# Row statistics spread over partitions by TensorE instead of through DRAM, in a hybrid convolution and attention step

**Profile.** How to read it: one execution, slowest core, us unless ns; L and a number is a source line. 1 busy time by engine, 2 the same in 40 slices (tenths; PEclk the granted TensorE clock), 3 DMA queues, 4 the chain that set the end, 5 groups by cost and what they waited for, 6 DMA issues and landing times.

```text
span 2087.7 us, 56859 instructions; the slowest of 8 cores (2054.8 to 2087.7 us)
## 1 busy us (share of the span) xinstructions
PE 1806.7 (87%) x20303; PEld 1049.3 (50%) x20456; DVE 1006.4 (48%) x1999; ACT 1027.4 (49%) x2366; POOL 459.5 (22%) x716
## 2 busy tenths in 40 slices
PE   1369995888799999999999879989879999999995
PEld 1235552454465556655654435544435555555542
DVE  0231113665365666665764421118636666666635
ACT  1443332465466556665654323325646666666631
POOL 2001103321122333232320011024212222222300
PEclk9779997988899999999899889999889999999898
DMA  9748777610613332232231158653032222221413
GB/s 183 148 84 173 156 163 119 95 26 6 105 29 54 70 59 41 42 70 50 55 62 16 19 110 168 140 104 82 9 53 47 48 48 49 48 46 29 79 26 121
DMA packets 108350, 158.19 MB, mean 76 GB/s; under 512 B 23596, under 2 KB 85164, under 8 KB 105388
## 3 DMA queue, kind: packets, MB, share of 16 engines
q0 software_dynamic: 27744, 81.51, 24.1%
q1 hardware_dynamic: 80332, 73.03, 14.9%
HBM read 200.76 MB, written 22.99 MB: 107 GB/s over the span
## 4 chain that ended last, share of the span: by engine, by line
PE 73%; DMA 11%; ACT 6%; issue 5%; DVE 3%; POOL 1%; ACTq 0%; SPq 0%; DVEq 0%; POOLq 0%
PE PS L693 22%; PE PS L858 8%; PE PS L779 7%; PE PS L740 6%; PE PS L877 5%; PE PS L814 5%; PE PS L794 4%; DMA TR<-rs 4%; PE PS L838 4%; PE PS L849 3%; PE PS L886 3%; DMA X<-x 2%; PE PS L847 2%; DMA ADAW<-ada_w 2%; ACT P L1025 1%
## 5 line engine op out<-in xcount | busy, mean ns | idle before, releaser
L1162 DVE TENSOR_REDUCE ST<-PS 128x1 f32<-128x896 f32 (+2 forms) x424 | 368.6, 870 | 326.4 <-PE PS L849 252.4
L1320 POOL TENSOR_TENSOR ST<-ST,POWS 128x1 f32<-128x1 f32 x424 | 230.8, 545 | 711.2 <-ACT P L1025 707.2
L1025 ACT ACTIVATE P<-PS,ST 128x896 bf16<-128x896 f32 (+2 forms) x424 | 351.6, 829 | 10.7 <-DVE ST L1162 8.6
L1014 ACT ACTIVATE OS<-PS,ST 128x64 bf16<-128x64 f32 x424 | 133.5, 315 | 201.2 <-PE PS L877 171.9
L1171 DVE COPY PT<-PS 128x896 bf16<-128x896 bf16 (+2 forms) x424 | 214.8, 507 | 26.1 <-PE PS L877 23.3
L858 PE MATMUL PS<-IDB,P 128*128 128x128 bf16 x2264 | 204.4, 224 | 1.5 <-ACT P L1025 1.3
L693 PE MATMUL PS<-HS,CAB 128*128 128x512 bf16 (+2 forms) x867 | 169.2, 351 | 35.7 <-ACT HS L920 31.9
L858 PEld LDWEIGHTS PS<-IDB,P 128*128 128x128 bf16 x2264 | 128.9, 98 | 123.4 <-issue 111.4
L693 PEld LDWEIGHTS PS<-HS,CAB 128*128 128x128 bf16 x896 | 86.6, 101 | 112.8 <-issue 54.7
L913 ACT ACTIVATE SQ<-X 128x512 bf16<-128x512 f32 (+3 forms) x168 | 91.1, 564 | 85.4 <-DMA X<-x 41.8
L1074 DVE SCALAR_TENSOR_TENSOR T<-X,AMOD,TR 128x512 f32<-128x512 f32 (+3 forms) x144 | 96.5, 702 | 67.7 <-DMA TR<-rs 67.5
(11 more groups left out here) (124 smaller groups left out, 2950.1 us busy)
## 6 DMA issues: line engine op xcount, KB each, us to landing
ADAW<-ada_w POOLq DMA_DIRECT2D x40, 512.0 KB, 7.1
U<-us SPq DMA_DIRECT2D x128, 135.0 KB, 4.2
NWP<-nwp POOLq DMA_DIRECT2D x16, 768.0 KB, 12.5
U<-up SPq DMA_DIRECT2D x64, 138.8 KB, 4.1
CAB<-cab POOLq DMA_DIRECT2D x16, 512.0 KB, 7.3
TM<-tm POOLq DMA_DIRECT2D x16, 480.0 KB, 10.1
U<-us SPq DMA_DIRECT2D x64, 75.0 KB, 4.4
ADA<-ada_w POOLq DMA_DIRECT2D x8, 512.0 KB, 23.6
```

The costliest lines, as they stand in the source:

```text
L1014: act.activation(out=OS[k % 4][:], in_=bank(6)[:, 0:64], func=AF.Copy, scale=ST[k % 8][:, 3:4]).then_inc(*mark("onorm", l, n, u))
L1025: act.activation(out=PB[k % 3][:, 0:nk], in_=PS[k % 2][:, lo:lo + nk], func=AF.Exp, bias=ST[k % 8][:, 1:2], scale=1.0, accum_out=ST[k % 8] ...
L1162: dve.tensor_reduce(out=ST[k % 8][:, 1:2], in_=PS[k % 2][:, lo:lo + key_count(unit)], axis=AX.X, op=ALU.max, negate=True).then_inc(*mark(" ...
L1320: pool.tensor_tensor(out=ST[k % 8][:, 3:4], in0=ST[k % 8][:, 2:3], in1=POWS[:, 0:1], op=ALU.pow).then_inc(*mark("inv", l, n, u))
```

**Starting point.**

| what | value |
|---|---|
| median, lowest, highest of 3 runs | 2097.33, 2081.95, 2099.97 us |
| profiled execution, its own time | 2088.75 us |
| its span on the slowest core | 2087.7 us |
| spans of the 8 cores | 2054.8 to 2087.7 us |
| mean granted TensorE clock of the cores | 0.925 to 0.935 |
| TensorE busy | 1806.7 us, 87% |
| VectorE, ScalarE, GpSimd busy | 1006.4, 1027.4, 459.5 us |
| chain that ended last | PE 73%, DMA 11%, ACT 6%, issue 5%, DVE 3%, POOL 1% |
| of it, DMA TR<-rs | 4% |

**Reference program.**

```python
def modulate(x, g, shift, scale):
    return rms_norm(x, g) * (1 + scale[:, None]) + shift[:, None]

def conv_branch(h, w_in, dw_w, dw_b, ln_g, ln_b, w_out):
    a, b, z = jnp.split(h @ w_in, 3, axis=-1)
    u = a * jax.nn.sigmoid(b)
    u = depthwise_conv31(u, dw_w) + dw_b
    u = layer_norm(u, ln_g, ln_b)
    u = jax.nn.silu(u) * jax.nn.silu(z)
    return u @ w_out

for i in range(DEPTH):                 # for the prompt and for the sample
    shift, scale, gate = ada_params(c, ada_w[i], ada_b[i])
    h = modulate(x, norm_g[i], shift, scale)
    out = conv_branch(h, ...) if i % 2 == 0 else (attention(h, ...) * silu(z)) @ na_w_out[i // 2]
    x = x + gate[:, None] * out
y = rms_norm(x, final_g)
```

**Patch.** Row statistics of all five tiles of the first norm, of the prompt tile of every norm and of the final norm are spread by TensorE from `RST` into a PSUM bank, which VectorE's scaling reads directly (`rspread`). The second gate tile's layer-norm statistics are spread like the first's. The statistics of the first norm are reordered among its projections, the identity's load is issued first, and the four modulation blocks inside the first tile of the convolution's phase B are left out there, so that they come in the second tile and later.

```diff
@@ -100,6 +100,11 @@
         out.append([(2, None)])
     out.append([(4, b) for b in range(4)])
     return out
+
+
+def spread_norm(l, ti):
+
+    return l in (0, DEPTH) or ti == 4
 
 
 def work_order():
@@ -196,7 +201,6 @@
         if conv:
             for ti in tl:
                 add(("lnstat", l, ti))
-            add(("lnread", l, tl[1]))
             add(("lnfill", l, tl[0]))
             add(("wo", l, 0))
             add(("wo", l, 1))
@@ -207,10 +211,14 @@
             for s in range(NCH + late):
                 if ti is not None and s < NCH:
                     add(("z", l, ti, s))
-                    if conv and i == 0 and s == 0:
-                        add(("spread", l, ti))
+                    if conv and i == 0 and s in (0, 2):
+                        add(("spread", l, tl[s // 2]))
+                    if conv and i == 0 and s == 3:
+                        add(("lnfill", l, tl[1]))
+                    if i >= 2 and s == 0 and l + 1 == DEPTH:
+                        add(("rspread", DEPTH, tl[i - 2]))
                     gates.append(("gate", l, ti, s))
-                    if i < 2 and conv and s % 2 == 1:
+                    if i == 1 and conv and s % 2 == 1:
                         ada_step()
                 if len(gates) > 1 or ti is None or s >= NCH:
                     order.extend(gates[:1])
@@ -219,6 +227,8 @@
                 if i > 0 and m >= 0:
                     prev = tl[i - 1]
                     add(("out", l, prev, m))
+                    if ti is None and m == 0 and l + 1 == DEPTH:
+                        add(("rspread", DEPTH, tl[i - 2]))
                     if m >= 2:
                         order.extend(stat(l + 1, prev, m - 2))
                     if left:
@@ -235,6 +245,8 @@
                 add(("cab", l + 1, 0))
             if ti == tl[-1] and l == 1:
                 add(("cab", l + 1, 1))
+        if l + 1 == DEPTH:
+            add(("rspread", DEPTH, tl[-1]))
         return left
 
     def proj(l, n):
@@ -262,7 +274,9 @@
                 add(("ph", l, item, 1))
             add(item)
 
-        for it in own[:3]:
+        whole(own[0])
+        add(("rspread", l, 4))
+        for it in own[1:3]:
             whole(it)
         order.extend(tail)
         for it in own[3:] + prompt:
@@ -341,15 +355,16 @@
         add(("adasum", 0, b))
     add(("amod", 0))
     before = {k: mods(0, ti) for k, ti in enumerate(tl)}
-    before[0] = stats(1) + before[0]
-    behind = {0: stats(2, 3), 1: stats(4)}
+    before[0] = [("rspread", 0, 0)] + before[0]
+    behind = {0: stats(1) + [("rspread", 0, 1)] + stats(2), 1: [("rspread", 0, 2)] + stats(3),
+              2: [("rspread", 0, 3)] + stats(4), 3: [("rspread", 0, 4)]}
     for l in range(DEPTH):
         if l % 2 == 0:
             conv_a(l, before, behind)
         else:
             na_a(l, left)
         left = phase_b(l)
-        before, behind = {2: left}, {}
+        before, behind = {2: left}, {0: [("rspread", l + 1, 4)]}
     order.extend(left)
     return order
 
@@ -385,8 +400,10 @@
             plan[it] = [take(6, "ln_var", l, tiles(l + 1)[-1])] if it[2:] == (0, tiles(l)[0]) else [(6, None)]
         elif what == "z":
             plan[it] = [turn((0, 1, 2), "zgate", *key)]
+        elif what == "rspread":
+            plan[it] = [take(4 + tiles(0).index(it[2]) % 2 if l == 0 else 6, "scaled", *key, NCH - 1)]
         elif what == "spread":
-            plan[it] = [take(b, "lnb_fill", *key) for b in (3, 4)]
+            plan[it] = [take(b, "lnb_fill", *key) for b in ((3, 4) if it[2] == tiles(l + 1)[0] else (5, 7))]
         elif what == "out":
             plan[it] = [turn((3, 4, 5), "x", *key)]
         elif what in ("q", "k", "v"):
@@ -444,7 +461,7 @@
             plan[it] = [take("k_out", *key)]
         elif what == "v" and it[3] == len(v_quads(it[1])) - 1:
             plan[it] = [take("v_out", *key)]
-        elif what == "rstd":
+        elif what == "rstd" and not spread_norm(*key):
             l, ti = key
             t, tr_at = tr_at % NTR, tr_at + 1
             tr_plan[key] = (t, tr_freed.get(t))
@@ -753,6 +770,16 @@
                                             start=(n == 0 and x == 0 and y == 0 and j == 0),
                                             stop=(n == NCH - 1 and ti == 4 and y == 1 and j == 3), skip_group_check=True)
                     ins.then_inc(*mark("lsum", l, n, ti))
+                elif what == "rspread":
+                    _, l, ti = it
+                    q = width(l, ti) // 4
+                    w.wait_ge(*need("idf"))
+                    w.wait_ge(*need("rst", l, ti))
+                    b = open_bank(it)
+                    for j in range(4):
+                        ins = pe.matmul(bank(b)[:, j:4 * q:4], lhsT=RST[0:q, j:j + 1].to_broadcast([q, 128]), rhs=IDF[0:q, 0:q],
+                                        start=(j == 0), stop=(j == 3), skip_group_check=True)
+                    ins.then_inc(*mark("rspread_ps", l, ti))
                 elif what == "spread":
                     _, l, ti = it
                     q, x = width(l + 1, ti) // 4, tiles(l + 1).index(ti)
@@ -1069,10 +1096,15 @@
                         w.wait_ge(*need("x_in%d" % ti))
                     else:
                         w.wait_ge(*need("x", l - 1, ti, c))
-                    w.wait_ge(*need("tr_in%d" % tr_slot[(l, ti)][0], l, ti))
+                    if spread_norm(l, ti):
+                        w.wait_ge(*need("rspread_ps", l, ti))
+                        rstd = bank(plan[("rspread", l, ti)][0][0], nt)
+                    else:
+                        w.wait_ge(*need("tr_in%d" % tr_slot[(l, ti)][0], l, ti))
+                        rstd = TR[tr_slot[(l, ti)][0]][:, :nt]
                     t = open_temp(it)
                     dve.scalar_tensor_tensor(out=t[:, :nt], in0=XT[ti][:, c, 0:nt], scalar=(AMOD[:, l, ti // 4, c:c + 1] if l < DEPTH else PV[:, 4, c:c + 1]),
-                                             in1=TR[tr_slot[(l, ti)][0]][:, :nt], op0=ALU.mult, op1=ALU.mult).then_inc(*mark("scaled", l, ti, c))
+                                             in1=rstd, op0=ALU.mult, op1=ALU.mult).then_inc(*mark("scaled", l, ti, c))
                 elif what == "ab":
                     _, l, n, ti = it
                     nt = width(l, ti)
@@ -1110,10 +1142,10 @@
                                              op1=ALU.subtract).then_inc(*mark("ln_var", l, ti))
                 elif what == "lnfill":
                     _, l, ti = it
-                    nt = width(l + 1, ti)
+                    nt, x = width(l + 1, ti), tiles(l + 1).index(ti)
                     w.wait_ge(*need("spread_ps", l, ti))
                     for y in range(2):
-                        ins = dve.tensor_copy(out=LNB[0][:, y * nt:y * nt + nt], in_=bank(plan[("spread", l, ti)][y][0], nt))
+                        ins = dve.tensor_copy(out=LNB[x][:, y * nt:y * nt + nt], in_=bank(plan[("spread", l, ti)][y][0], nt))
                     ins.then_inc(*mark("lnb_fill", l, ti))
                 elif what == "z" and l % 2 == 0:
                     _, l, ti, n = it
@@ -1261,7 +1293,7 @@
                     nt = width(l + 1, ti)
                     x = tiles(l + 1).index(ti) % 2
                     t, emptied = temps[it][0]
-                    if ti == tiles(l + 1)[0]:
+                    if ti in tiles(l + 1)[:2]:
                         w.wait_ge(*need("lnb_fill", l, ti))
                     else:
                         w.wait_ge(*need("lnb_in%d" % x, l, ti))
@@ -1279,7 +1311,7 @@
                     w.wait_ge(*need("cmp", l, ti))
                     k = stat_order.index((l, ti))
                     if k >= 1:
-                        w.wait_ge(*need("rs_out", *stat_order[k - 1]))
+                        w.wait_ge(*need("rspread_ps" if spread_norm(*stat_order[k - 1]) else "rs_out", *stat_order[k - 1]))
                     pool.tensor_tensor(out=RST[0:q, :], in0=CMP[0:q, 0, :], in1=POWS[0:q, 1:5], op=ALU.pow).then_inc(*mark("rst", l, ti))
                 elif what == "nwp":
                     _, l, n = it
@@ -1323,18 +1355,18 @@
             sp, w = nc.sync, Once(nc.sync)
             ends = defaultdict(int)
 
+            sp.dma_start(out=IDF[:], in_=ident_d).then_inc(*mark("idf", by=16))
             sp.dma_start(out=CV[:], in_=cvec_d).then_inc(*mark("aux", by=16))
             sp.dma_start(out=PV[:], in_=pv_d).then_inc(*mark("aux", by=16))
             sp.dma_start(out=ADAB[:], in_=adab_d).then_inc(*mark("aux", by=16))
             sp.dma_start(out=TAPS[:], in_=taps_d[:, 0]).then_inc(*mark("aux", by=16))
             sp.dma_start(out=XT[0][:], in_=xt_d[0]).then_inc(*mark("x_in0", by=16))
-            sp.dma_start(out=IDF[:], in_=ident_d).then_inc(*mark("idf", by=16))
             for it in order:
                 what, l = it[0], it[1]
                 if what == "tapsin":
                     w.wait_ge(*need("taps", 0, NCH - 1))
```

(4 more changed lines are left out.)

**Estimate beforehand.** The prediction took TensorE to bound the kernel (87% of the span), so the change acts where it stands still. It summed 21 + 12 + 6 + 9 - 1 + 4 - 2 = 49 us, from 2097.3 to 2050 us, range 2030 to 2076.

**After the run.** Run time went down by 3.1%.

| | kernel before | changed kernel |
|---|---|---|
| median (lowest to highest), 4 runs each | 2094.03 us (2081.95 to 2099.97) | 2037.24 us (2018.35 to 2073.8) |
| profiled execution, span of its slowest core | 2087.7 us | 2017.3 us |
| spans of the 8 cores | 2054.8 to 2087.7 us | 2003.5 to 2017.3 us |
| granted clock of the cores | 0.925 to 0.935 | 0.940 to 0.946 |

The changed kernel takes 0.9692 of the time before, 95% interval 0.9642 to 0.9743.

What follows compares the result with a forecast made beforehand.

Steps and rivals of the forecast that it cites:

- The gate stage: After the first convolution: moving the modulation blocks a tile later, where TensorE waits 14.01 us, gains about 12 us.
- the price of the second gate tile's spread: Second gate tile: its two evictions cost VectorE about 2 us over both layers.
- The start: First norm's statistics: hops of 28.0 us less 2.0 for the spread and 5 for a projection block, 21 us gained.
- 28.0 us of two DMA hops: At the start, tile 1's reciprocal roots travel by DMA for 12.46 + 15.57 = 28.0 us after it lands at 54.2.
- a projection block that now runs first: At the start, one projection block of about 5 us (an estimate) stands ahead of tile 1's squares.
- The later tiles keep their serial order of spread, scaling and projection, so they keep that gain: At the start, the tiles after tile 1 keep its gain of 21 us and add little.
- Ahead of layer 1: Prompt tile's norm: TensorE's 5.81 us idle and about 2 us of clock, less 2.0 for the spread, gain 6 us.
- ahead of layer 3: Prompt tile's norm: TensorE's 8.73 us idle and about 2 us of clock, less 2.0 for the spread, gain 9 us.
- about 2 us of clock: After TensorE's idle time ahead of layers 1 and 3, its lower granted clock for some microseconds; about 2 us gained each.
- Ahead of layer 2: Prompt tile's norm: the scaling stands behind two blocks in VectorE's order, so the spread costs 1 us.
- The end: Before the last scaling VectorE waits 9.04 us; about 5 go, the other two final spreads cost 1 net: 4 gained.
- The rival: Thirteen spreads wait in TensorE's queue for GpSimd's powers, saved waits return as weight waits: 2122 us; slower had chance 0.03.

**Why the gain was larger than predicted.**

The main cause of the measured gain is that TensorE no longer waits, or waits less, for row statistics and modulation weights that came by DMA: 22 us in the gate stage of layer 0, 16 at the start, 16 in the prompt norms ahead of layers 1 and 3, 5 at the end, 59 of 65 us. The granted clock of the cores rose from 0.925-0.935 to 0.940-0.946 along with it. The busy times of TensorE (1806.7 us before, 1829.3 after) don't compare, as the trace of before lacks some matmul records (20303 of them beside 20456 weight loads). The forecast was a gain of 49 us, to 2050; measured were 64.5, to 2029.5, just past the low end of the range, 2030.

**The gate stage, forecast 12 less 2 us, measured 21.9: the step that failed is the price of the second gate tile's spread.** The prediction took the move of the modulation blocks, whose weights TensorE waited for, as a gain of 12 us, and the spread of the second gate tile's statistics as a cost of about 2 us on VectorE, with no gain. Four kernels show the stage (from the last convolution of layer 0 to the first output projection, median of 8 cores, and its step against the changed kernel):

| second gate tile's statistics | blocks in the first tile | blocks moved |
|---|---|---|
| through DRAM | 56.1 us, +21.3 | 44.7 us, +9.4 |
| spread by TensorE | 53.2 us, +18.4 | 34.6 us, 0 |

- The spread is a gain: 9.4 us on top of the moved blocks. With only these statistics sent through DRAM again, GpSimd waited 10.5 to 16.1 us for them, VectorE for GpSimd, and TensorE 9 to 12 us for a modulation row that VectorE evicts behind that work. In the kernel before, GpSimd waited at most 3.0 us, as the statistics came in while TensorE waited for the blocks' weights. Taking only the longer wait away shows the other.
- The move alone, with the statistics still through DRAM, gains 21.3 - 9.4 = 11.9 us. That is the forecast 12, but by luck: it was read from the longest single wait of one core, 14.01 us. On the eight cores the waits for these weights came to 16.6 to 22.0 us, median 18.4, and it was the second wait, which the forecast didn't have, that left 11.9 of them.
- Beside the spread the move is worth 18.4 us. About 5 of these belong to neither wait: blocks and spread use the same PSUM bank, and the spread waited 4.9 us for it where both stood in the first tile.

**The start, forecast 21 us, measured 15.6: three steps failed here too.** The reasoning was 28.0 us of two DMA hops, less 2.0 for the spread, less 5 for a projection block that now runs first, and the later tiles were to keep that gain. Tile 1's projection did come 20.2 us earlier, but two of the steps were wrong by about as much in opposite directions.

- The block cost 0.7 us and not 5. Tile 1 of x was taken to land at 54.2 us as before, but without the first norm's trips through DRAM its load took 40.6 to 42.8 us from issue and not 46.4 to 47.8, and the block fitted in. With the trips put back it took 45.6 to 46.9. How they hold the load back, no run isolates.
- The new order puts the statistics of the next tile ahead of a tile's scaling on VectorE, which the sum left out. Tile 1's roots were spread at 64.1 us, and its scaling began at 68.58.
- "The later tiles keep their serial order of spread, scaling and projection, so they keep that gain" failed: tile 3 and the prompt tile came only 15.4 and 15.1 us earlier, because the prompt tile's statistics now stand between the projections of tiles 2 and 3, whose distance grew from 9.2 to 13.9 us.

With the statistics spread but in their old order, the first convolution started 7.6 us earlier than before, and 5.7 of them are tile 1's squares beginning sooner. The 28.0 us of the hops had been mostly covered there by the statistics of tiles 2 and 3: VectorE waited 5.5 to 7.6 us for the roots. The new order gave another 7.4 us. With the new order and DRAM trips the first convolution started 8.6 us later than before. So half of the start's gain is had in the old order, and the other half exists only because the spread makes the new order possible.

**The small DMA was slowest in the busiest stretches.** In the kernel with the new order and the first norm's statistics through DRAM, the write of the roots (2 KB for a tile of 512) took 9.08 and 13.27 us in the first 84 us, with the DMA engines busy at 0.94 and more, and 3.86 us at 123.58 us, with them at 0.02. In the changed kernel the same write took 2.06 us at 1129.78 us, with them at 0.50, so the load is not all of it. The Trainium skill, "DMA: Bandwidth & Descriptors", section "Anatomy of one DMA", puts the fixed cost of a DMA issued through GpSimd at about 2.0 us; these writes are SyncE's, the last of them agrees, the first two took over 4 and 6 times that, and the measurement decides. Its section "Issuing engines are not separate DMA queues" says that DMAs started by different engines run on the same 16 DMA engines and interleave. The trace agrees: with the second gate tile's statistics through DRAM, SyncE's last write of them was held 13.88 us at its issue and waited for 13.9 us more, while the weights that GpSimd had started loaded and the DMA engines were busy for 0.94 of the time (325 to 352.9 us, one core); the read behind it took 4.1 us.

**The prompt norms.** Ahead of layer 1 forecast 6, measured 6.7; ahead of layer 3 forecast 9, measured 9.6. The wait of TensorE, plus about 2 us of clock, less 2.0 for the spread gave both within 0.7 us; the part of the clock was not measured by itself. With these spreads alone taken away, layer 1 gave back 6.5, layer 3 only 4.7; the rest of layer 3's 9.6 is not explained. Ahead of layer 2 a cost of 1 was forecast and a gain of 1.0 measured, which is small beside the scatter of the cores (0.4 us lost to 7.1 gained). The price of 2.0 for the spread was read from a row with two statistics; with one it is about half, 1.05 us at a granted clock of 1.00 and 1.13 in layer 3.

**The end.** Forecast 4 us of 9.04, measured 4.9: VectorE's wait before the last scaling fell from 9.04 to 3.69 us, each read on one core. No run puts this spread back, so this rests on the trace alone.

**Not foreseen, and still open:** 4.9 us in the stretch that ends at layer 1's last output projection (1.2 lost to 7.7 gained over the cores). There the read of the broadcast roots took 8.5 us before and 5.0 after on one core, and VectorE's wait fell from 9.44 to 4.86. It came back (+3.9 to +4.7) in the runs without the moved blocks, without the first norm's spreads and without the prompt's, and not with the gate tile's statistics through DRAM (-0.3), with the old order (+0.1) or, though that kernel lacks the moved blocks too, with both edits of the gate stage put back (+1.3). No run isolates it, and it may be scatter.

The rival, spreads that hold TensorE's in-order queue for GpSimd's powers and a time of 2122 us, did not come: TensorE waited over 1 us for the roots only twice in the whole kernel, 3.5 us in all on every core.

**What to carry to other kernels.**

When a small result has to cross partitions in a stretch in which weights stream in, keep it off the DMA engines: a spread by small matmuls on TensorE cost 1 to 2 us where the trip through DRAM took 7 to 10 us in calmer stretches and 19 to 28 early on, while weights loaded. The trip's length is not its price, though: of 28.0 us VectorE stood still for 5.5 to 7.6. Before a wait is called the price of a stage, look for a second one that lies beside it on another engine; taking one of them away pays only down to the other (11.9 us, and 21.3 with both). Read such a wait on several cores; it was 16.6 to 22.0 us on the eight of one execution. And when a latency shrinks, look at the order of the work again, since an order that was a loss with the long latency (8.6 us here) can become a gain (7.4 us) with the short one.

**What the runs showed of the hardware.**

One spread of 512 statistics (4 float32 matmuls in the program, 8 records of 128x128 in the trace) follows the granted clock. Windows of the changed kernel, core 7, which in the first two rows hold some other matmuls too (stretch in us, its length, busy us of TensorE, its weight loads, VectorE, ScalarE and GpSimd, granted clock, DMA share, GB/s):

```profile
62.00:64.00 2.00, 1.97 (x11) 1.97 (x11) 0.00 (x0) 0.00 (x0) 0.00 (x0) 0.50 0.92 262
1154.00:1155.20 1.20, 1.20 (x11) 1.08 (x10) 0.05 (x1) 0.60 (x1) 1.20 (x2) 1.00 0.00 0
2006.40:2008.50 2.10, 2.05 (x8) 1.78 (x8) 0.00 (x0) 0.00 (x0) 0.00 (x0) 0.50 0.00 0
```

At a granted clock of 1.00 (2.4 GHz) the spread took 1.05 us, and at 0.50 (1.2 GHz) 2.05 us, both times right after TensorE had waited (1.74 and 1.80 us) behind a run of short matmuls with waits between them. So where TensorE had stood waiting for the roots, the spread took twice what it took amid other work at full clock.

VectorE's scaling of eight chunks of 128x512 float32 took 5.36 us with the roots read from a PSUM bank, and 5.39 us with them read from SBUF: leaving them in PSUM cost nothing here.

The load of 2 MB of x took 5.5 us less (41.4 us from issue against 47.0, medians) once the first norm's statistics no longer went through DRAM beside it.

The same waits for modulation blocks differed between the cores of one execution, from 16.6 to 22.0 us in all, without any difference in their programs.
